# Output projection in 512x512 blocks, three of them inside the group loop, and GpSimd making the low halves of the first two MLP blocks

## The edit

- The blocks of `w_out` are 512 rows x 512 columns instead of 256 x 1024, still eight. `("o", p, half)` takes rows 512p to 512p+511, which need `y` of groups 2p and 2p+1, and one column half.
- Three of them, (0, 0), (0, 1) and (1, 0), are multiplied inside iterations 4, 5 and 6, in a bank of the projection's ring of three, and VectorE adds each result to `x` there. Five stand behind the loop.
- The order of the blocks in the stream, the order in which they come free, and the assignment of split buffers follow from two lists. The fourth split buffer is first used by block ("o", 3, 1).
- ScalarE and VectorE make one more block in each of iterations 4 to 6, and the blocks behind the loop come at other places among the parts of the last scan. The state output of the last group moves behind the addition to `x`.
- GpSimd makes the low halves of `B_MLP0` and `B_MLP0 + 1`; before, it made that of `B_MLP0 + 1` alone.
- The features for the first MLP are transposed into other banks, and the extra raw buffers take other blocks.

```diff
-EXTRA = ((31,), (34, 43), (37, 46), (38, 47))
+EXTRA = ((31,), (36, 45), (39, 48), (40, 49))
+O_AT = {4: (0, 0), 5: (0, 1), 6: (1, 0)}
+def projection_order():
+    order = []
+    for g in range(GROUPS):
+        order += [("bc", g), ("x", g)] + ([("o", *O_AT[g])] if g in O_AT else []) + [("z", g)]
+    return order + [("o", 1, 1), ("o", 2, 0), ("o", 3, 0), ("o", 3, 1), ("o", 2, 1)]
...
-POOL_LOWS = (B_MLP0 + 1, B_CM + 1, B_MLP1 + 1)
+POOL_LOWS = (B_MLP0, B_MLP0 + 1, B_CM + 1, B_MLP1 + 1)
...
             pool.dma_start(conv_out, conv_rows[:, :, :]).then_inc(conv_stored, 16)
+            make_low(B_MLP0)
+            make_low(B_MLP0 + 1)
             pool.wait_ge(st_add, GROUPS)
...
-            make_low(B_MLP0 + 1)
             for turns in EXTRA:
...
-            def w_out(j):
-                pe.wait_ge(ylo_done, j + 1)
-                accumulate(B_OUT + j, (yT_hi, yT_lo), 2 * j, j == 0)
+            def out_products(p, half, bank, k0, k1, start, stop):
+                b = o_block(p, half)
+                block_ready(b)
+                w = weights(b, 4)
+                for k in range(k0, k1):
+                    pe.wait_ge(ylo_done, 2 * p + k // 2 + 1)
+                    mm = three(ps[:, bank, :], [t[:, 4 * p + k, :] for t in (yT_hi, yT_lo)], [q[:, k, :] for q in w],
+                               start and k == k0, stop and k == k1 - 1)
+                if k1 == 4:
+                    mm.then_inc(o_done, 1)
+                return mm
...
+                    if i == 2 and g in O_AT:
+                        bank_free(pe, UNITS.index((g, "o")))
+                        out_products(*O_AT[g], unit_bank(g, "o"), 0, 4, True, True)
             pe.wait_ge(tap_done, 3 * (4 * GROUPS - 1))
+            out_products(1, 1, ACC + 1, 0, 4, True, False)
+            scan_4(GROUPS - 2)
+            scan_1(GROUPS - 1)
             pe.wait_ge(z_done, GROUPS)
-            w_out(0)
-            scan_1(GROUPS - 1)
-            scan_4(GROUPS - 2)
-            w_out(1)
+            out_products(2, 0, ACC, 0, 4, True, False)
             scan_2(GROUPS - 1)
-            w_out(2)
+            out_products(3, 0, ACC, 0, 2, False, False)
             scan_3(GROUPS - 1)
-            w_out(3)
-            w_out(4)
+            out_products(3, 1, ACC + 1, 0, 2, False, False)
             scan_4(GROUPS - 1)
-            w_out(5)
-            pe.wait_ge(ylo_done, GROUPS - 1)
-            accumulate_last(B_OUT + W_OUT - 2, (yT_hi, yT_lo), 2 * (W_OUT - 2), 0)
+            out_products(2, 1, ACC + 1, 0, 4, False, False)
+            out_products(3, 0, ACC, 2, 4, False, True)
+            out_products(3, 1, ACC + 1, 2, 3, False, False)
+            to_features(0, 0)
+            out_products(3, 1, ACC + 1, 3, 4, False, True)
...
 # ScalarE, behind the loop
-            prepare(B_OUT + 3)
+            prepare(o_block(3, 0))
+            y_root(GROUPS - 2)
             scan_exps(GROUPS - 1)
-            prepare(B_OUT + 4)
-            y_root(GROUPS - 2)
-            prepare(B_OUT + 5)
             y_high(GROUPS - 2)
-            prepare(B_OUT + 6)
+            prepare(o_block(2, 1))
             y_squares(GROUPS - 1)
-            prepare(B_OUT + 7)
+            nc.scalar.activation(root[:, 15:16], eps[:, 0:1], ACT.Sqrt).then_inc(warmed, 1)
             y_root(GROUPS - 1)
+            prepare(B_MLP0)
             y_high(GROUPS - 1)
...
 # VectorE, inside the loop
-                prepare(3 * g + 3)
+                prepare_next()
+                if g in O_AT:
+                    add_out(g)
+                    prepare_next()
...
 # VectorE, behind the loop
             scan_inputs(GROUPS - 1)
-            prepare(B_OUT + 3)
+            norm_y(GROUPS - 2)
             scan_decays(GROUPS - 1)
             add_earlier(GROUPS - 1)
-            norm_y(GROUPS - 2)
             y_low(GROUPS - 2)
+            prepare(o_block(3, 0))
             gate_y(GROUPS - 1)
-            prepare(B_OUT + 6)
+            prepare(o_block(3, 1))
             norm_y(GROUPS - 1)
+            prepare(o_block(2, 1))
             y_low(GROUPS - 1)
-            prepare(B_OUT + 7)
-            states(GROUPS - 1)
...
             add_products(0, B_MLP0 - 1)
+            states(GROUPS - 1)
             mlp(B_MLP0, 0, 0)
```

More of the change, by code:

```diff
@@ L53 @@
 AHEAD = 3
-EXTRA = ((31,), (34, 43), (37, 46), (38, 47))
+EXTRA = ((31,), (36, 45), (39, 48), (40, 49))
 W_IN = BUFS * GROUPS
-W_OUT = DI // (2 * P)
+W_OUT = 8
+O_AT = {4: (0, 0), 5: (0, 1), 6: (1, 0)}
 W_CM = CMW // 512
@@ L82, in raw_slot, with release_order, o_block @@
     return n % RAWS, ring[n - RAWS] if n >= RAWS else None
-def split_buffer(b):
[L90 to L93, removed]
+def projection_order():
[3 more added lines that the diff above has]
+    return order + [("o", 1, 1), ("o", 2, 0), ("o", 3, 0), ("o", 3, 1), ("o", 2, 1)]
+def release_order():
+    order = []
+    for g in range(GROUPS):
+        order += [("bc", g)] + ([("o", *O_AT[g])] if g in O_AT else []) + [("x", g), ("z", g)]
+    return order + [("o", 1, 1), ("o", 2, 0), ("o", 2, 1), ("o", 3, 0), ("o", 3, 1)]
+PROJ_ORDER = projection_order()
+PROJ_RELEASES = release_order()
+O_RELEASES = [what for what in PROJ_RELEASES if what[0] == "o"]
+SPARE = PROJ_ORDER.index(("o", 3, 1))
+def o_block(p, half):
+    return PROJ_ORDER.index(("o", p, half))
+def split_buffer(b):
+    if b < BUFS:
+        return b, None
+    if b == SPARE:
+        return BUFS, None
+    n = b - (BUFS if b < SPARE else BUFS + 1)
+    before = PROJ_ORDER.index(PROJ_RELEASES[n]) if n < B_MLP0 else n
+    return split_buffer(before)[0], before
 def mlp_order():
@@ L277, in program, with x_tile @@
         B_DECAY, B_BTR, B_XTR, B_Y = 3, 4, 5, 7
-        def x_tile(k):
-            return ps[:, TR + 2 * (k // 4) + k % 2, k % 4 // 2 * P:(k % 4 // 2 + 1) * P]
+        def x_tile(k, n):
+            first = (MIX, MIX + 1, B_DECAY, B_XTR) if n == 0 else (TR, TR + 1, MIX, MIX + 1)
+            return ps[:, first[2 * (k // 4) + k % 2], k % 4 // 2 * P:(k % 4 // 2 + 1) * P]
         def gelu_bank(kind, i):
@@ L308, in program @@
         unit_done, tap0_done, tap_done, silu_done = sem("unit_done"), sem("tap0_done"), sem("tap_done"), sem("silu_done")
+        o_done, o_added = sem("o_done"), sem("o_added")
         z_done, rows_kept = sem("z_done"), sem("rows_kept")
@@ L337, in program @@
         block = ctx.enter_context(nc.Block())
+        UNITS = []
+        for g in range(GROUPS):
+            UNITS += [(g, 0), (g, 1), (g, 2)] + ([(g, "o")] if g in O_AT else []) + [(g, 3), (g, 4)]
         def bank_free(engine, u):
@@ L343, in bank_free @@
                 return
-            g, i = divmod(u - 3, 5)
-            if i == 4:
+            g, i = UNITS[u - 3]
+            if i == "o":
+                engine.wait_ge(o_added, O_RELEASES.index(("o", *O_AT[g])) + 1)
+            elif i == 4:
                 engine.wait_ge(z_done, g + 1)
@@ L358, in used @@
                 return
-            if b < W_IN:
-                engine.wait_ge(unit_done, 5 * (b // 3) + (2, 4, 5)[b % 3])
+            if b >= B_MLP0:
+                engine.wait_ge(w_used, b - B_MLP0 + 1)
+                return
+            what = PROJ_ORDER[b]
+            if what[0] == "o":
+                engine.wait_ge(o_done, O_RELEASES.index(what) + 1)
             else:
-                engine.wait_ge(w_used, b - W_IN + 1)
+                engine.wait_ge(unit_done, 5 * what[1] + {"bc": 2, "x": 4, "z": 5}[what[0]])
         def high(b):
@@ L385, in unit_bank @@
         def unit_bank(g, i):
-            return (5 * g + i) % 3
+            return UNITS.index((g, i)) % 3
         OWN = (MAIN, 4, MAIN, MAIN)
@@ L497, in bias_rows @@
             def bias_rows():
-                pool.wait_ge(w_used, W_OUT)
+                pool.wait_ge(o_done, W_OUT)
                 for i in range(2):
@@ L613, in project @@
             def project(g, i):
-                u, bank = 5 * g + i, unit_bank(g, i)
-                b = 3 * g + (0, 0, 1, 1, 2)[i]
+                u, bank = UNITS.index((g, i)), unit_bank(g, i)
+                b = PROJ_ORDER.index((("bc", "bc", "x", "x", "z")[i], g))
                 block_ready(b)
@@ L717, in accumulate_last @@
                         block_ready(b + j)
-                        if norm == 0 and j == 1:
-                            pe.wait_ge(ylo_done, GROUPS)
                         w = weights(b + j, 2)
@@ L734, in to_features @@
                 if n == 0:
-                    pe.wait_ge(st_add, GROUPS)
                     pe.wait_ge(yz_done, GROUPS)
+                    pe.wait_ge(cdec_done, GROUPS)
+                    pe.wait_ge(dec_done, GROUPS)
                 else:
@@ L740, in to_features @@
                     c0 = (4 * half + k) * P
-                    mm = pe.transpose(x_tile(4 * half + k), x[:, c0:c0 + P], ident[:, :])
+                    mm = pe.transpose(x_tile(4 * half + k, n), x[:, c0:c0 + P], ident[:, :])
                 mm.then_inc(hT_tr, 1)
-            def w_out(j):
```

(79 more changed lines are left out.)

## The computation

```python
# layer 0, cut
proj = h @ w_in                       # z, x, B, C, dt   (w_in: 1024 x 6176)
xbc  = silu(causal_conv(proj))        # 4 taps
y, h_final = ssd_scan(x, dt, A, B, C, h0)     # 8 groups, chunks of 128 positions
y = y + x * d_skip
y = y * silu(z)
y = rmsnorm_per_group(y) * norm_g     # groups of 256 features
x_res = x_res + y @ w_out             # w_out: 2048 x 1024, the output projection
x_res = x_res + relu(rmsnorm(x_res) @ w_up) ** 2 @ w_down
```

## Baseline

| | before |
|---|---|
| time, median of 3 runs | 551.5 us (551.28 to 552.02) |
| time of the profiled execution | 551.29 us |
| its span, slowest core (core 4) | 549.6 us |
| spans of the 8 cores | 542.7 to 549.6 us |
| TensorE busy | 521.6 us (95%) |
| VectorE busy | 449.0 us (82%) |
| ScalarE busy | 397.7 us (72%) |
| GpSimd busy | 56.5 us (10%) |
| VectorE making a low half (mean of one) | 2.28 us |
| ScalarE making a high half (mean of one) | 1.90 us |
| GpSimd making a low half (mean of one) | 4.84 us |
| weights and other transfers | 136.00 MB, mean 247 GB/s |

### Its profile

The page is one execution under the profiler, slowest core; times in us unless marked ns, Lnnn a source line. Parts: engine busy times, 40 slices in busy tenths (PEclk is TensorE's granted clock), DMA queues, the critical chain, the costliest instruction groups (busy, mean ns, idle before and its releaser), DMA issues.

```text
span 549.6 us, 7204 instructions; the slowest of 8 cores (542.7 to 549.6 us)
## 1 busy us (share of the span) xinstructions
PE 521.6 (95%) x2700; PEld 434.1 (79%) x2700; DVE 449.0 (82%) x554; ACT 397.7 (72%) x453; POOL 56.5 (10%) x64
## 2 busy tenths in 40 slices
PE   3999899999999999998899999999999999989995
PEld 3789788888888888886678888887778777777774
DVE  2777899898989898988779888869798868877774
ACT  5667567575757676678398887879986799777772
POOL 1201201010101011110210050030000030000000
PEclk9999999999999999999999999999999999999998
DMA  8895334344344434649969999999999999999951
GB/s 201 318 343 199 147 116 154 119 150 125 143 126 144 138 131 141 204 170 308 333 205 320 354 335 334 346 342 339 345 333 326 348 350 341 341 337 336 339 179 38
DMA packets 21555, 136.00 MB, mean 247 GB/s; under 512 B 3040, under 2 KB 3824, under 8 KB 6160
## 3 DMA queue, kind: packets, MB, share of 16 engines
q1 hardware_dynamic: 19584, 129.53, 70.0%
q0 software_dynamic: 1936, 6.00, 3.4%
HBM read 132.69 MB, written 2.79 MB: 247 GB/s over the span
## 4 chain that ended last, share of the span: by engine, by line
PE 56%; DMA 17%; ACT 12%; DVE 10%; issue 3%; SPq 0%; ACTq 0%; DVEq 0%
PE ps L531 43%; DMA w_raw<-w_blocks 15%; ACT w_hi L921 6%; DVE w_lo L1182 5%; ACT h L921 2%; PE ps L665 2%; PE ps L628 2%; DMA x<-x_in 2%; DVE h L1182 2%; PE ps L656 1%; PE ps L684 1%; PE ps L687 1%; DVE h L1439 1%; PE ps L559 1%; PE ps L803 1%
## 5 line engine op out<-in xcount | busy, mean ns | idle before, releaser
L1182 DVE TENSOR_TENSOR w_lo<-w_raw,w_hi 128x2048 fp32r<-128x2048 f32 (+1 forms) x89 | 202.0, 2280 | 29.2 <-ACT w_hi L921 28.7
L531 PE MATMUL ps<-w_hi,h 128*128 128x512 f32 (+1 forms) x656 | 197.1, 374 | 5.8 <-DVE h L1439 5.5
L921 ACT ACTIVATE w_hi<-w_raw 128x2048 fp32r<-128x2048 f32 (+1 forms) x92 | 174.6, 1902 | 28.2 <-DMA w_raw<-w_blocks 25.5
L531 PEld LDWEIGHTS ps<-w_hi,h 128*128 128x128 f32 x656 | 119.6, 188 | 31.9 <-DVE h L1439 9.5
L531 PE MATMUL ps<-w_lo,h 128*128 128x512 f32 (+1 forms) x328 | 121.1, 369 | 0.0
L531 PE MATMUL ps<-h,w_hi 128*128 128x512 f32 x368 | 115.5, 395 | 0.0
L531 PEld LDWEIGHTS ps<-h,w_hi 128*128 128x128 f32 x368 | 68.0, 188 | 13.4
L531 PE MATMUL ps<-h,w_lo 128*128 128x512 f32 x184 | 71.7, 390 | 0.0
L531 PEld LDWEIGHTS ps<-w_lo,h 128*128 128x128 f32 x328 | 61.9, 189 | 9.6
L531 PE MATMUL ps<-h 128*128 128x512 f32 x264 | 66.6, 399 | 0.9 <-DVE h L1182 0.8
L1182 DVE TENSOR_TENSOR h<-w_raw,h 128x2048 fp32r<-128x2048 f32 x21 | 48.1, 2290 | 14.0 <-ACT h L921 14.0
(11 more groups left out here) (208 smaller groups left out, 659.0 us busy)
## 6 DMA issues: line engine op xcount, KB each, us to landing
w_raw<-w_blocks SPq DMA_DIRECT2D x112, 1024.0 KB, 15.3
arena<-w_blocks SPq DMA_DIRECT2D x7, 1024.0 KB, 9.6
arena<-hstate POOLq DMA_DIRECT2D x8, 256.0 KB, 3.1
st_out<-arena POOLq DMA_DIRECT2D x8, 256.0 KB, 3.0
arena<-x_in SPq DMA_DIRECT2D x3, 512.0 KB, 7.0
w_raw<-w_blocks SPq DMA_DIRECT2D x2, 512.0 KB, 12.0
arena<-vg POOLq DMA_DIRECT2D x1, 1024.0 KB, 18.6
x<-x_in SPq DMA_DIRECT2D x1, 512.0 KB, 9.2
```

Of the source, the lines that this page charges most:

```text
L531: mm = pe.matmul(out, left[a], right[b], start=first and n == 0, stop=last and n == 2)
L921: nc.scalar.activation(high(b)[:, cols], raw(b)[:, cols], ACT.Copy).then_inc(hi_done, 1)
L1182: nc.vector.tensor_tensor(low(b)[:, cols], raw(b)[:, cols], high(b)[:, cols].bitcast(F32), ALU.subtract).then_inc(lo_done, 1)
```

## Expected

Bound by a ScalarE and VectorE chain behind the loop: 8.3 + 24.5 = 32.8 us against 36.6, about 4 us gained, perhaps 1 us more at the first MLP; predicted 546.5 us, range 542.5 to 551.

## Timing with the edit

Run time went up by 2.3%.

The changed kernel took 564.9 us (median of four runs, 562.05 to 582.91) against 551.4 us of the kernel before (median of four, 551.18 to 552.02). The ratio is 1.0226 with a 95% interval of 1.0184 to 1.0268: 2.3% slower, some 12.5 us; that it is slower is clear, whether by more than 2% the interval leaves open. One run of 582.91 us was disturbed and is left out of the ratio.

The account below looks back on a forecast made before the run.

Parts of the forecast that it names:

- The stretch behind the loop is bound by a chain through ScalarE and VectorE, not by TensorE's work: From 238.7 to 275.3 us, last group's scan and norm with block splitting set the pace; about 10 us of TensorE lost.
- Three blocks inside the loop lengthen it by 8.3 us, and VectorE has room for its part: Group loop: three blocks of 12 matmuls, 2.8 us each, end it 8.3 us later; VectorE's extra 3 us or so fit.
- Behind the loop 24.5 us suffice in place of 36.6 us, since the chain holds fewer splits: Loop end to output projection's end: 60 matmuls (13.8 us) and the scan remain; 24 to 25 us replace 36.6.
- The first MLP block's low half comes off VectorE, a gain: Low half at 270.35 us leaves VectorE, helping reach 24 to 25 us; MLP starting with blocks split perhaps 1 us more.
- The transfers advance, as earlier splits release raw buffers: Transfers stalled at 280 to 290 us, share 0.67, awaiting raw buffers; earlier splits free those, so the gain survives.
- The strongest way to the other side: Taps in iterations 4 to 6 2 us late each, GpSimd's 4.84 us low halves delay MLP: 554 us; slower 0.11.

## Afterwards

### Why the prediction was wrong

The forecast was 546.5 us (range 542.5 to 551), faster; the kernel became 2.3% slower, 564.9 us.

**Main cause.** VectorE makes the low halves of the last three output-projection blocks at the wrong places among the parts of the last group's scan. TensorE takes its work in a fixed order, and a block's first product stands ahead of scan_3 in one case and of scan_4 in the other. So scan_3, the part of the scan whose result VectorE gates next and whose last input was ready at 257.8 us, began at 262.6 us, behind products whose low half VectorE made only after the low part of `y` of group 6; scan_4 waited likewise for a low half made behind the gating. VectorE meanwhile stood idle 4.91 us, waiting for scan_3, and then made the next low half when its own next step was wanted. TensorE stood 3.68, 3.36 and 4.30 us for the three low halves. With these three low halves moved forward, and nothing else changed, the ratio to the kernel before fell from 1.0226 to 1.0092: 7.4 us of the loss. Part of that is the clock: after such gaps TensorE ran at a granted clock of 0.50 (1.2 GHz), with matmuls 0.427 us apart in place of 0.23. With the gaps filled by added matmuls, whose result nobody reads, the granted clock stayed at 1.00 and the kernel gained 2.6 us, so the gaps are the cause and the clock their consequence.

**Second cause.** GpSimd's subtraction for the first MLP block fell on VectorE's last low half of `y`, which took 4.78 us in place of 0.42 us on every core. Once the splits were early, giving that block back to VectorE gained 5.4 us (ratio 0.9994), and merely letting GpSimd start later gained 4.2 us (1.0015). Alone, in the changed kernel, the same edit gained nothing (1.0241), since the low half came out while TensorE was still busy at the low clock with a block that had started late. Together the two, 7.4 and 5.4 us, account for the whole of the 12.5 us. How it divides depends on which is mended first: with GpSimd's part already taken back, moving the three low halves gained 13.6 us (1.0241 to 0.9994).

The Trainium skill, page "SBUF — State Buffer", section "SBUF: two separate sides", says that VectorE with two inputs in SBUF and a GpSimd instruction that reads SBUF contend for a pair of ports that is an exclusive lock: whoever starts first has it for the whole instruction. The traces agree: the low half of `y`, 0.42 us by itself, took 4.78 us in the changed kernel and ended 0.28 us after GpSimd's subtraction, and 4.53 us with the low halves early, where GpSimd had started 0.25 us ahead of it.

Point by point:

- *The stretch behind the loop is bound by a chain through ScalarE and VectorE, not by TensorE's work.* Right before. In the changed kernel TensorE's own products stand on that chain too (2.43, 2.92 and 6.64 us), each behind a low half.
- *Three blocks inside the loop lengthen it by 8.3 us, and VectorE has room for its part.* Right: 8.1 us, mean of the eight cores, so VectorE added nothing to it.
- *Behind the loop 24.5 us suffice in place of 36.6 us, since the chain holds fewer splits.* This is the step that failed. From the end of the loop to the last product of the output projection it took 37.6 us (mean of the eight cores; 36.1 us before, and 36.6 us on the core that the forecast was read from). I counted how many splits were left on the chain and not which engine waited for which of them: fewer splits, but each now between two steps of the scan. The diff showed it: `prepare(o_block(3, 0))` ahead of `gate_y` on VectorE, and the same block's products ahead of `scan_3` on TensorE. The amount itself was near what good places allow: with both defects mended the same stretch took 25.9 us. That is partly luck, as 60 matmuls at the loop's pace (13.8 us) and the scan (estimated at 4.5 us) make 18.3 us, and the sum named no wait for the rest. Since the loop had grown by 8 us, the first MLP's transposes came 1.5 us earlier than before (270.6 against 272.1 us, means of the eight cores), and the time shows no gain (0.9994).
- *The first MLP block's low half comes off VectorE, a gain.* No gain: in the changed kernel it made no difference (1.0226 with it, 1.0241 without), and once the low halves were early it cost 5.4 us. It took 2.28 us off an engine that had idle time, and put 4.4 us (4.78 less 0.42) on the instruction that ended the chain.
- *The transfers advance, as earlier splits release raw buffers.* Wrong, and this is a second step that failed. The three blocks inside the loop did bring them forward: 43.0 MB by 240 us against 41.0 (means of the eight cores). But from 260 to 270 us their share was 0.50 against 1.01 before, and by 350 us they had moved 71.0 MB against 74.9. From there on they ran at 341 GB/s and share 1.00 in both kernels, so the delay of 10.4 us at the first MLP went to the end whole. Early splits did not bring the lead back: with both defects mended 74.9 MB had been moved by 350 us, no more than before, and from 260 to 270 us the share was 0.44. In that kernel SyncE's queue, which issues in order, waited up to 11.0 us (6.6 before) for the gating of the last `y`, which frees the extra raw buffers. Whether this wait kept the 1.5 us from the time is not shown; no run gave those buffers to other blocks.
- *The strongest way to the other side: delayed taps in iterations 4 to 6, and GpSimd's slowness, 554 us.* The direction was that of the result and the price far too low. The loop's 8.1 us are its added products, so the taps were not delayed beyond that. GpSimd's slowness is worth 0.82 and 1.06 us of TensorE's waiting once its overlap is gone. What cost most, the time for which it held VectorE, was not in that price.

### What to carry to other kernels

Where engines run fixed queues, a step moved to another place must be laid out on both queues: for each product ask where its input is made on the other engine, and what stands behind the product that this engine will need next. Fill the idle time of the chain with splits, never the moment at which the chain's next step is ready. Before giving work to GpSimd, look whether VectorE has a short, urgent instruction on SBUF in the same microseconds; if it has, start GpSimd behind that instruction, which was worth 4.2 us here. Ask also whether what is gained behind the loop moves the transfers, where these run without a break for the rest. Take back parts of a change in pairs too: the second cause could not be seen until the first was mended.

### What the runs showed of the hardware

A short VectorE instruction can be held for as long as GpSimd's long one lasts: a subtraction of 128x256 took 4.78 us instead of 0.42 us. The profile shows that wait as part of the instruction's own duration, not as idle time before it. It holds the other way as well: GpSimd's 128x2048 subtraction, 4.60 us when undisturbed, showed 6.37 us where VectorE's own subtraction of 2.29 us was running as it began. VectorE instructions with one of their two inputs in PSUM were not held. In the changed kernel's timeline, GpSimd's second subtraction runs from 283.99 us, and VectorE's work in it keeps its usual 0.61 and 0.68 us:

```profile
283.99 4.60 POOL L486 TENSOR_TENSOR w_lo<-w_raw,w_hi 128x2048 fp32r<-128x2048 f32 x1 [2.98 <-ACT w_hi L979]
...
286.00 0.61 DVE L1497 SCALAR_TENSOR_TENSOR h<-ps,feat_sb,h 128x128 fp32r<-128x128 f32 x2 [0.24 <-ACT h L1146]
...
286.53 0.68 DVE L1513 TENSOR_TENSOR x<-x,ps 128x512 f32<-128x512 f32 x1
```
